# Pooling sums as running sums, a new order of a block's first projections, and four x buffers in a hybrid encoder layer on eight cores

**Trace summary.** One profiled execution on the slowest core, in us unless ns is written; L12 is line 12 of the kernel. 1 busy time (PEld: TensorE's weight loads), 2 busy tenths in 40 slices (PEclk: granted clock), 3 DMA queues, 4 the chain that ended last, 5 costly groups with the idle time before them and its releaser, 6 DMA issues.

```text
span 1524.9 us, 27680 instructions; the slowest of 8 cores (1512.3 to 1524.9 us)
## 1 busy us (share of the span) xinstructions
PE 1328.8 (87%) x8064; PEld 734.0 (48%) x8064; DVE 925.6 (61%) x2230; ACT 575.1 (38%) x920; POOL 343.2 (23%) x427
## 2 busy tenths in 40 slices
PE   2589999979799999999589999897785799999996
PEld 2355555545355555554256454544332355555542
DVE  0327777776536677774536666676533446777774
ACT  5323343335433433342534343344322533334311
POOL 4112324412101223221202122322101012222310
PEclk9979999999989999999789999999898899999998
DMA  9999559596700422528601656556298401340654
GB/s 194 137 139 242 76 125 142 112 218 209 261 15 2 104 12 94 147 97 186 234 14 31 30 126 31 125 29 160 105 84 233 152 15 11 95 105 1 133 78 136
DMA packets 96953, 169.36 MB, mean 111 GB/s; under 512 B 18805, under 2 KB 77661, under 8 KB 91179
## 3 DMA queue, kind: packets, MB, share of 16 engines
q1 hardware_dynamic: 45723, 141.86, 38.8%
q0 software_dynamic: 51088, 25.74, 14.6%
HBM read 150.43 MB, written 42.89 MB: 127 GB/s over the span
## 4 chain that ended last, share of the span: by engine, by line
PE 64%; DVE 13%; DMA 12%; issue 6%; POOL 2%; ACT 2%; DVEq 1%; SPq 1%; another core or an unknown queue 0%; POOLq 0%; ACTq 0%
PE ps L559 37%; PE ps L520 10%; PE ps L591 6%; DVE sb_yo L1083 3%; DMA sb_xpT<-x 3%; DMA sb_ycatT<-w_ada 3%; DMA sb_xsn<-x 2%; PE ps L578 2%; DMA sb_pslot<-scrP 1%; DMA sb_pslot<-w_out 1%; PE ps L624 1%; PE kvb L608 1%; DVE sb_Call L1188 1%; DVE sb_yo L962 1%; PE ps L596 1%
## 5 line engine op out<-in xcount | busy, mean ns | idle before, releaser
L559 PE MATMUL ps<-sb_hT,sb_hslot 128*128 128x512 bf16 (+1 forms) x2304 | 499.2, 367 | 42.9 <-DVE sb_qT L1128 19.2
L559 PEld LDWEIGHTS ps<-sb_hT,sb_hslot 128*128 128x128 bf16 x2304 | 212.3, 99 | 282.0 <-issue 69.8
L559 PE MATMUL ps<-sb_hT,sb_pslot 128*128 128x512 bf16 (+1 forms) x1152 | 250.6, 369 | 7.3 <-DMA sb_pslot<-scrP 5.0
L1362 POOL TENSOR_TENSOR sb_stt<-sb_stt,sb_mhalf 128x1 f32<-128x1 f32 x132 | 72.8, 552 | 735.5 <-DVE sb_stt L1197 732.9
L805 ACT ACTIVATE sb_vaug<-ps 128x256 bf16<-128x256 f32 x132 | 50.7, 384 | 413.2 <-DVE sb_PT L1150 412.0
L559 PEld LDWEIGHTS ps<-sb_hT,sb_pslot 128*128 128x128 bf16 x1152 | 106.3, 100 | 118.4 <-issue 16.9
L520 PE MATMUL ps<-sb_hslot,sb_ycatT 128*128 128x512 bf16 x528 | 130.3, 404 | 18.0 <-DVE sb_ycatT L1170 8.4
L591 PE MATMUL ps<-sb_hslot,sb_hT 128*128 128x256 bf16 x1056 | 138.1, 274 | 0.0
L520 PE MATMUL ps<-sb_pslot,sb_ycatT 128*128 128x512 bf16 x528 | 122.3, 386 | 7.8 <-DMA sb_pslot<-w_out 4.7
L591 PEld LDWEIGHTS ps<-sb_hslot,sb_hT 128*128 128x128 bf16 x1056 | 102.8, 98 | 39.9 <-issue 4.2
L1170 DVE SCALAR_TENSOR_TENSOR sb_ycatT<-ps,sb_vecT,sb_gm 128x128 bf16<-128x128 bf16 x264 | 79.7, 344 | 46.2 <-PE ps L642 43.0
(11 more groups left out here) (212 smaller groups left out, 1896.0 us busy)
## 6 DMA issues: line engine op xcount, KB each, us to landing
sb_hslot<-scrH SPq DMA_DIRECT2D x12, 2560.0 KB, 19.4
sb_pslot<-scrP SPq DMA_DIRECT2D x18, 1024.0 KB, 15.9
sb_xpT<-x SPq DMA_DIRECT2D x34, 512.0 KB, 21.2
y<-sb_yo SPq DMA_DIRECT2D x33, 512.0 KB, 3.1
sb_xsn<-x SPq DMA_DIRECT2D x27, 512.0 KB, 7.2
sb_hslot<-w_in POOLq DMA_DIRECT2D x20, 512.0 KB, 29.8
scrH<-sb_hslot SPq DMA_DIRECT2D x4, 2560.0 KB, 10.5
scrP<-sb_pslot SPq DMA_DIRECT2D x6, 1024.0 KB, 8.3
```

The lines of the kernel that those rows point to most:

```text
L559: ins = pe.matmul(banks[b][:, 0:gr.n], lhsT=W[:, kc, col:col + 128], rhs=hT[:, kc, gr.cols], start=kc == 0, stop=kc == 7)
L1362: pool.tensor_tensor(out=t[:, 12:13], in0=t[:, 11:12], in1=mhalf[:, 0:1], op=ALU.pow).then_inc(*did("pool_pow", "pow", *c))
```

**Old kernel.**

| | before |
|---|---|
| time, median of 3 | 1528.29 us (1527.59 to 1617.86) |
| the profiled execution's own time | 1526.44 us |
| span of the profiled core (slowest of 8, 1512.3 to 1524.9) | 1524.9 us |
| TensorE busy with matmuls | 1328.8 us, 87% |
| VectorE busy | 925.6 us, 61% |
| ScalarE busy | 575.1 us, 38% |
| GpSimd busy | 343.2 us, 23% |
| mean granted TensorE clock of that core | 0.95 |
| span and TensorE busy, 447 to 650 us (inside block 1) | 203.0 and 199.2 us |
| span and TensorE busy, 700 to 745 us (end of block 1), clock | 45.0 and 26.4 us, 0.82 |
| span and TensorE busy, 745 to 792 us (start of block 2), clock | 47.0 and 39.6 us, 0.80 |

**Computes.**

```python
h = rmsnorm(x, g_norm) * (1 + scale) + shift          # scale, shift, gate from c @ w_ada
u = h @ w_in
xp, zp, q, k, v, o, zm, ig, fg = split(u)
# A: four channel groups of 256, trailing windows of w = 2, 4, 8, 16 tokens
ext = concatenate([buf, xp])                          # 15 earlier rows in front (zeros for a prompt)
pooled_g = windowed_sum(ext, w) / min(pos + 1, w) - xp
y_pool = (pooled_g @ w_pool[g]) * pool_scale * silu(zp)
# B: four mLSTM heads of 256, per token:
C = exp(..) * C + exp(..) * outer(k, v);  hm = (q @ C) / max(|q @ n|, exp(-m))
y_m = headnorm(hm) * g_head * sigmoid(o) * silu(zm)
x = x + gate * (concatenate([y_pool, y_m]) @ w_out);  y = rmsnorm(x, g_final)
```

**Patch.** For prompt tokens both halves of a group's channels are now summed on VectorE, each by one running sum (`tensor_tensor_scan`: add the element that enters the window, subtract the one that leaves it). It starts from the sum of the window before the first token, which one small instruction forms. The halo in front of the tokens has 16 columns instead of 15. GpSimd keeps its adds for sample tokens only. In a block's first step the order of projections becomes zp, k, o, z, xp, q instead of xp, zp, q, k, o, z, and the first head's weights are loaded in the order k, o, z, q, v. The norms of blocks 1 and 2 load x into four buffers instead of two; the third and fourth lie in the tile of the sample states (`Cs`), whose load then waits for the norm.

```diff
     for m in MBS:
...
-        for k, part in enumerate(part_in(m, *steps[0])):
+        parts = list(part_in(m, *steps[0]))
+        parts = parts[2:4] + parts[6:] + parts[:2] + parts[4:6]
+        for k, part in enumerate(parts):
             out += part
             if k == 0:
                 out.append(("gateV", m.mi))
-            if k == 2:
+            if k == 6:
                 out.append(("gateE", m.mi))
...
+    def xbufs(mi):
+
+        return 4 if mi <= SAMPLE_BLOCK else 2
+
     def xbuf(mi, i):
         if mi == 0:
             return [xsn[0], xsn[1], yv[0], yv[1], yo[0], yo[1], gate_bc][i][:] if i < 7 else xs[0][:, 0:D]
-        return xsn[i % 2][:]
+        k = i % xbufs(mi)
+        return xsn[k][:] if k < 2 else Cs[:].rearrange("p a b c -> p (a b c)")[:, (k - 2) * 1028:(k - 2) * 1028 + D]
...
         def win(m, g, tg, f):
...
-                for k in range(steps):
-                    step, lo = 2 ** k, 2 ** (k + 1) - 1
-                    if k:
-                        dve.wait_ge(*over("wadd", mi, g, tg, k - 1))
-                    dve.tensor_tensor(out=bufs[k % 2][:, :, lo:total], in0=cur[:, :, lo:total], in1=cur[:, :, lo - step:total - step], op=ALU.add).then_inc(*did("dve_wadd", "wadd", mi, g, tg, k))
-                    cur = bufs[k % 2]
...
+                sums = (yv, yo)[f][par][:, 0:gr.T]
+                dve.wait_ge(*over("xp", mi, g, tg, f))
+                zero = m.first and tg == 0
+                if not zero:
+                    dve.scalar_tensor_tensor(out=sums[:, 0:w], in0=E[:, 0, h - w:h], scalar=1.0, in1=E[:, 0, h - w:h], op0=ALU.mult, op1=ALU.max,
+                                             accum_out=wini[:, f:f + 1]).then_inc(*did("dve_wini", "wini", mi, g, tg, f))
+                    dve.wait_ge(*over("wini", mi, g, tg, f))
+                dve.tensor_tensor_scan(out=sums, data0=E[:, 0, h:total], data1=E[:, 0, h - w:total - w], initial=0.0 if zero else wini[:, f:f + 1],
+                                       op0=ALU.add, op1=ALU.subtract).then_inc(*did("dve_wadd", "wscan", mi, g, tg, f))
+                dve.wait_ge(*over("wscan", mi, g, tg, f))
...
-            for b, c0 in ((0, 2048), (1, 5120), (2, 6144), (3, 3072), (4, 4096)):
+            for b, c0 in ((3, 3072), (1, 5120), (2, 6144), (0, 2048), (4, 4096)) if h == 0 else ((0, 2048), (1, 5120), (2, 6144), (3, 3072), (4, 4096)):
...
-            elif what == "wsum":
+            elif what == "wsum" and m.groups[a[2]].sample:
                 win(m, a[1], a[2])
...
         def xld(mi, i):
             if mi:
-                if i >= 2:
-                    sp.wait_ge(*over("xid", mi, i - 2))
+                if i >= xbufs(mi):
+                    sp.wait_ge(*over("xid", mi, i - xbufs(mi)))
...
         def Cs_in(mi, h):
+            if h == 0:
+                sp.wait_ge(*over("xid", mi, TMB // 128 - 1))
...
             elif what == "xin":
-                xld(a[0], 0)
-                xld(a[0], 1)
+                for i in range(xbufs(a[0])):
+                    xld(a[0], i)
             elif what == "xid":
-                if a[0] and a[1] + 2 < m.ntile:
-                    xld(a[0], a[1] + 2)
+                if a[0] and a[1] + xbufs(a[0]) < m.ntile:
+                    xld(a[0], a[1] + xbufs(a[0]))
```

More of the change, by code:

```diff
@@ L65, in __init__ @@
         self.nseg, self.T = (4, 32) if sample else (1, n)
+        self.halo = 15 if sample else 16
 class Mb:
@@ L129, in part_in @@
         yield [("halo", m.mi, i, tg), ("xp", m.mi, i, tg, 0)]
-        yield [("xp", m.mi, i, tg, 1)]
-        yield [("zp", m.mi, i, tg, 0), ("wsum", m.mi, i, tg)]
+        yield [("xp", m.mi, i, tg, 1)] + ([] if tg or i else [("wsum", m.mi, i, tg)])
+        yield [("zp", m.mi, i, tg, 0)] + ([("wsum", m.mi, i, tg)] if tg or i else [])
         yield [("zp", m.mi, i, tg, 1)] + ([("poolo", m.mi, i, "prompt")] if m.last and (i, tg) == (3, 1) else [])
@@ L310, in program @@
     sm4 = sb("sm4", [128, 64])
-    Xd = sb("Xd", [128, 4, 12])
     modT = sb("modT", [128, 24, 6])
+    Xd = modT[:, 16:24, :].rearrange("p (a b) c -> p a (b c)", a=4)
     Amod = sb("Amod", [128, 8, 6])
@@ L329, in program @@
     gm = two("gm", [128, 2, NT], BF16) + [sb("gm2", [128, 2, 128], BF16)]
-    xpT = two("xpT", [128, 2, 15 + NT])
+    xpT = two("xpT", [128, 2, 16 + NT])
+    wini = sb("wini", [128, 2])
     szp = two("szp", [128, 2, NT], BF16) + [sb("szp2", [128, 2, 128], BF16)]
@@ L334, in program @@
     yo = two("yo", [128, D])
-    halo = sb("halo", [128, 8, 15])
+    halo = sb("halo", [128, 8, 16])
     halos = sb("halos", [128, 8, 4, 15])
@@ L388, in win_bufs @@
     def win_bufs(gr, g, pair):
[L390 to L394, removed]
+        return [seg(gr, b[:, 530:718]) for b in pair]
     def dl_row(part):
@@ L430, in ext @@
             return seg(gr, (yv, yo)[f][0][:, 720:908])
-        return seg(gr, xpT[par][:, f, 0:gr.nseg * (15 + gr.T)])
+        return seg(gr, xpT[par][:, f, 0:gr.nseg * (gr.halo + gr.T)])
     def last_of_slot(mi, g):
@@ L1049, in halo_in @@
                 elif tg:
-                    ins = dve.tensor_copy(out=E[:, 0, 0:15], in_=ext(gr, 1 - par, f)[:, 0, gr.T:gr.T + 15])
+                    ins = dve.tensor_copy(out=E[:, 0, 0:16], in_=ext(gr, 1 - par, f)[:, 0, gr.T:gr.T + 16])
                 elif m.first:
-                    ins = dve.memset(E[:, :, 0:15], 0.0)
+                    ins = dve.memset(E[:, :, 0:16], 0.0)
                 else:
-                    ins = dve.tensor_copy(out=E[:, 0, 0:15], in_=halo[:, 2 * g + f, :])
+                    ins = dve.tensor_copy(out=E[:, 0, 0:16], in_=halo[:, 2 * g + f, :])
             ins.then_inc(*did("dve_halo", "halo", mi, g, tg))
@@ L1059, in xp @@
             dve.wait_ge(*over("full", *use))
-            dve.tensor_copy(out=ext(gr, PAR[(m.mi, g, tg)], f)[:, :, 15:15 + gr.T], in_=seg(gr, banks[ring.bank[use]][:, 0:gr.n])).then_inc(*did("dve_xp", *use))
+            dve.tensor_copy(out=ext(gr, PAR[(m.mi, g, tg)], f)[:, :, gr.halo:gr.halo + gr.T], in_=seg(gr, banks[ring.bank[use]][:, 0:gr.n])).then_inc(*did("dve_xp", *use))
         def win(m, g, tg, f):
             mi, gr, par, w = m.mi, m.groups[tg], PAR[(m.mi, g, tg)], 2 ** (g + 1)
-            total = 15 + gr.T
+            h, total = gr.halo, gr.halo + gr.T
@@ L1065, in win @@
             E = ext(gr, par, f)
-            bufs = win_bufs(gr, g, yv if f == 0 else yo)
-            cur, steps = E, g + 1
             if f == 0:
-                cur = bufs[(steps - 1) % 2]
-                dve.wait_ge(*over("wsum", mi, g, tg))
-            else:
                 if mi == 0 and g == 0 and tg == 0:
                     dve.wait_ge(*over("xid", 0, 7))
[L1074 to L1078, removed]
-                for k in range(steps):
-                    step, lo = 2 ** k, 2 ** (k + 1) - 1
-                    if k:
-                        dve.wait_ge(*over("wadd", mi, g, tg, k - 1))
-                    dve.tensor_tensor(out=bufs[k % 2][:, :, lo:total], in0=cur[:, :, lo:total], in1=cur[:, :, lo - step:total - step], op=ALU.add).then_inc(*did("dve_wadd", "wadd", mi, g, tg, k))
-                    cur = bufs[k % 2]
-                dve.wait_ge(*over("wadd", mi, g, tg, steps - 1))
@@ L1086, in win @@
-            oth = bufs[steps % 2]
+            elif mi and g == 0 and tg == 0:
+                pm = MBS[mi - 1]
+                dve.wait_ge(*over("yst", mi - 1, pm.ntile - 1))
+                dve.wait_ge(*over("yst", mi - 1, pm.ntile - 2))
+            if gr.sample:
+                bufs = win_bufs(gr, g, yv if f == 0 else yo)
+                sums = bufs[g % 2]
+                if f == 0:
+                    dve.wait_ge(*over("wsum", mi, g, tg))
+                else:
+                    dve.wait_ge(*over("xp", mi, g, tg, 1))
+                    cur = E
+                    for k in range(g + 1):
+                        step, lo = 2 ** k, 2 ** (k + 1) - 1
+                        if k:
+                            dve.wait_ge(*over("wadd", mi, g, tg, k - 1))
+                        dve.tensor_tensor(out=bufs[k % 2][:, :, lo:total], in0=cur[:, :, lo:total], in1=cur[:, :, lo - step:total - step], op=ALU.add).then_inc(*did("dve_wadd", "wadd", mi, g, tg, k))
+                        cur = bufs[k % 2]
+                    dve.wait_ge(*over("wadd", mi, g, tg, g))
+                sums = sums[:, :, h:total]
+            else:
+                sums = (yv, yo)[f][par][:, 0:gr.T]
[8 more added lines that the diff above has]
+                dve.wait_ge(*over("wscan", mi, g, tg, f))
+                sums = sums.unsqueeze(1)
@@ L1094, in win @@
             edge = m.first and tg == 0
-            ins = dve.scalar_tensor_tensor(out=seg(gr, pooledT[par][:, f, 0:gr.n]), in0=cur[:, :, 15:total], scalar=1.0 / w, in1=E[:, :, 15:total], op0=ALU.mult, op1=ALU.subtract)
+            ins = dve.scalar_tensor_tensor(out=seg(gr, pooledT[par][:, f, 0:gr.n]), in0=sums, scalar=1.0 / w, in1=E[:, :, h:total], op0=ALU.mult, op1=ALU.subtract)
             if edge:
```

(11 more changed lines are left out.)

**Outcome.** New time over old: 0.9716, so faster.

The changed kernel took 1483.12 us (median of 8 runs, 1480.56 us the lowest), the kernel before 1527.94 us over the 10 runs made beside it: a ratio of 0.9716 with a 95% interval of 0.969 to 0.9742, so 44 us less. Medians of several of these kernels include executions in a slower state of the chip that a program on 8 cores falls into now and then; all ratios are of undisturbed runs.

A forecast was written before the change was run, and what follows sets the result against it. It took TensorE as the limit inside blocks, with idle time where blocks meet. Savings of 13 (order), 8 (x buffers) and 3 (clock) made 24 us: 1528 - 24 = 1504 us, 8 times in 10 between 1488 and 1522 us.

The forecast's parts named there:

- The main cause: At four block starts TensorE waits 18.9 us for xp copies behind the gates; ScalarE's projections first would save 13 us.
- 3 us for the clock: Shorter stalls would slightly lift TensorE's clock of 0.80 to 0.82 around 745 us, an estimated 3 us saved.
- the pooling term: Prompt sums: VectorE's 84.5 us of adds become 77 us of scans plus some 10 us of starting sums; no saving counted.
- off the chain: VectorE's about 3 us of extra pooling work would not lie on the chain, TensorE being the limit inside a block.
- The x buffers: Where blocks meet, four buffers issue x loads earlier; of 15.3 us in two waits for normed x, 8 us saved.
- the residual loads: Where blocks meet, these and the output projection would limit once x loads are issued earlier, so only 8 us saved.
- The feared case: Scans at twice the estimate, 77 us more VectorE work; a third reaching TensorE gives about 1530 us; over 2% slower: 0.04.

**Why the prediction was wrong.**

It forecast 1504 us, 24 us saved, with the range down to 1488 us; measured were 1483 us and 44 us saved.

**The main cause was found, and sized too small.** At each block's start VectorE computes the gates for 9 to 10 us with one copy of a projection result queued behind them; the ring of four PSUM banks runs out and TensorE stops. Putting ScalarE's projections first removes the stop: in blocks 1 to 3 the first steps fell from 34.6, 36.7 and 35.0 us to 29.0, 29.0 and 30.3 us, 18 us in all. With the old order put back alone the ratio to the kernel before rose from 0.9716 to 0.9826 (17 us) and 18.6 us of waits on that copy were back; with the old order and only the gates moved behind both copies the first steps were 27.5 to 31.5 us again. This is the largest single cause of the outcome. The prediction had 13 us here, over four block starts, and 3 us for the clock in the whole kernel. Two things were off. Less of the wait turned up elsewhere than it allowed for: in the first steps of blocks 1 to 3 TensorE's idle time fell from 19.8 to 7.4 us. And the clock gave more: by the granted clock these three steps lost 11.9 us at the lower level before and 4.2 us after (half of the time at 1.2 GHz, summed over the medians of the blocks). The Trainium skill, "TensorE: Matmul & The Clock Gate", Part 1, says that an array that has idled runs at half its rate for a while; the trace agrees, with 0.80 and 0.86 of full clock in the 10 us around the 4.20 us stall. On the other side, a fourth of the expected gain was in block 0, and nothing was gained there: its eight steps took 261.1 us before and 261.5 us with the new order alone, since the first step's 5 us went into a wait of 5.0 us, right behind it, for the last load of w_ada, the weights of scale, shift and gate.

**The step that failed is the pooling term.** The prediction said that VectorE's own work hardly moves (about 3 us more), that this lies off the chain, and that GpSimd, losing its adds, saves nothing; so the part stood at nothing in the sum. It was worth 11 us: that is what putting the old sums back alone cost (ratio 0.9791, whose interval just touches that of the whole change; the stages below decide it). VectorE was busy for 914.1 us in place of 925.6 us. That is near the forecast by luck in part: 81.0 us of scans replaced 84.5 us of adds and the starting sums took 15.2 us where some 10 were estimated, but the operations that use the sums fell by 11.9 us, which was not counted. What failed is the words "off the chain". The adds stood in one place. For the fourth group VectorE ran four of them one behind the other, 5.6 us, and the q copy that TensorE's ring needed waited behind them; the profile before had that wait in plain sight, 19.2 us in 15 waits on the q copies, and it fell to 2.5 us. A running sum is one scan of 1.21 to 1.28 us whatever the window, and the two halves stand in different places.

- In blocks 1 and 3 the seven later steps fell from 215.2 to 210.4 us and from 215.1 to 211.3 us; with the old sums back they were 215.2 and 215.1 us again. With GpSimd summing one half of the channels and one scan left on VectorE they were 212.5 and 211.4 us, so the shortened chain is most of it.
- Block 0 fell from 261.1 to 250.9 us, and TensorE's waits on q copies in it from 8.3 us to none. With the old sums back it took 263.4 us, with 8.3 us of these waits; with GpSimd summing one half 259.6 us, with 3.8 us. So here GpSimd's adds cost something too: beside them a scan took 2.15 us in place of 1.28 us. Of the 10 us, 3.3 us were lost again behind the block, where the output weights now land later than they are needed. That block 0 has more such waits than blocks 1 and 3 (8.3 us against 3.8 and 4.2 us) was not isolated; more small VectorE operations stand between its sums and the q copy.

Calling VectorE off the chain was read from TensorE's 98% busy share inside block 1 (199.2 of 203.0 us). The 3.8 us that were left were not nothing: in that stretch TensorE waited 3.8 us, in three waits, for the q copies, and for nothing else that the trace lists.

**The x buffers were sized right, in one block instead of two.** Predicted were 8 us, from the waits before blocks 1 and 2; with two buffers put back alone the stretch before block 2 took 93.4 us instead of 85.3 us, 8.1 us. As forecast, the residual loads, still on two buffers, then ended the wait. Before block 1 the transposes waited 4.8 us for the normed x with two buffers and with four, so nothing was gained there. Put back alone, the order, the sums and the buffers cost 17, 11 and 9 us by the ratios, each known to within 8 to 10 us; the sum of 37 us and the measured 44 us agree within that.

The feared case, scans at twice the estimate, did not come: estimated 1.2 us, measured 1.21 to 1.28 us.

The block 2 steps with the sample work show no gain (282.9 and 284.2 us), and their cores differ by over 10 us; that stays open.

**What to carry to other kernels.**

Look at what stands in front of a short copy that frees a PSUM bank: in an in-order queue a 0.7 us copy behind 9 to 10 us of other work stopped TensorE for 3 to 7 us and cost its clock beside. Moving that work behind the copy or taking another engine's projections meanwhile gave the same. A share of an engine's busy time says little about such bursts: replacing work by as much work in shorter pieces gained 4 to 5 us in two blocks and most of 10 us in a third. Before crediting an early gain, see whether a load stands right behind it: in block 0 the first step's 5 us went into a wait for weights, and 3.3 of the block's 10 us into another.

**What the runs showed of the hardware.**

A scan of 128x512 took 1211 to 1284 ns on VectorE and one of 4x1024 2338 ns, about 2.3 to 2.5 ns for each column whatever the partitions; a two-input add of 4x1024 took 1212 ns, half of that. The Trainium skill, "DVE: opcode table, instruction layouts, handler registers and perf-mode slots", section 6, says that the built-in scan runs at half throughput; the trace agrees.

VectorE's operations grow beside GpSimd's adds. With GpSimd summing one half, the scans took 1932 ns in the mean in place of 1284 ns, and the 128x4 start sum 480 ns in place of 153 ns. The Trainium skill, "SBUF — State Buffer", section "SBUF: two separate sides", says that VectorE with two SBUF inputs and GpSimd reading SBUF take turns on a shared port, each for a whole instruction; these times go that way. It also lengthened the gate computation before (an add of 4x1024 took 1832 ns beside GpSimd's first sum and 1212 ns without it), yet that was not on the way: with the old order the first steps stayed long without GpSimd's sum too.
